# Half of one 2 MB weight load issued as sixteen eight-partition transfers in a float32 decoder layer with 32 experts

### Which function is being tuned?

```python
def expert_block(args):
    e, toks = args
    xt = h_pad[toks]
    gu = xt @ w_gate_up[e] + b_gate_up[e]          # (tokens, 1024) @ (1024, 2048)
    g = jnp.minimum(gu[:, 0::2], SWIGLU_LIMIT)
    u = jnp.clip(gu[:, 1::2], -SWIGLU_LIMIT, SWIGLU_LIMIT)
    act = (u + 1.0) * g * jax.nn.sigmoid(SWIGLU_ALPHA * g)
    return act @ w_down[e] + b_down[e]             # (tokens, 1024) @ (1024, 1024)
```

### What does the change do?

For expert 29 the first of the two down slots was filled by one transfer of 128 partitions x 16 KB. Now one transfer of 128 partitions x 8 KB brings its columns 0:2048, and sixteen transfers of eight partitions x 8 KB bring its columns 2048:4096. The sixteen count on a semaphore of their own, `narrow_full`, which TensorE waits for between r = 1 and r = 2. The bytes, their places and all other loads are the same.

```diff
+            def narrow_load(e, pos):
+
+                rows, place = rows_of_block(e, 2), place_of(pos)
+                sp.dma_start(place[:, 0:2048], rows[:, 0:2048]).then_inc(slot_full[pos], 16)
+                for p in range(0, P, 8):
+                    sp.dma_start(place[p:p + 8, 2048:4096], rows[p:p + 8, 2048:4096]).then_inc(narrow_full, 16)
...
                     for s in range(2):
                         sp.wait_ge(ring_used, freed + first + 4 + s)
-                        half_load(e - 1, KC // 2 + s, (first + 4 + s) % SLOTS)
+                        if e == NE - 2 and s == 0:
+                            narrow_load(e - 1, (first + 4) % SLOTS)
+                        else:
+                            half_load(e - 1, KC // 2 + s, (first + 4 + s) % SLOTS)
...
-            def down(s, arrival, pieces=None):
+            def down(s, arrival, second=None, count=0):
                 w, pos, turn = arrival
                 t.wait_ge(slot_full[pos], 16 * turn)
                 for r in range(4):
-                    if pieces is not None and r == 2:
-                        t.wait_ge(last_full, 16 * pieces)
+                    if second is not None and r == 2:
+                        t.wait_ge(second, count)
...
                     for s in range(2):
-                        down(s, down_place(level, q, j, s))
+                        if closes(q, j) and j == 2 * GE - 2 and s == 0:
+                            down(s, down_place(level, q, j, s), narrow_full, 256 * (level + 1))
+                        else:
+                            down(s, down_place(level, q, j, s))
...
-                down(1, last_down_place(level, 1), level + 1)
+                down(1, last_down_place(level, 1), last_full, 16 * (level + 1))
```

More of the change, by code:

```diff
@@ L309, in hybrid_layer @@
         rows_low = sem("rows_low")
-        ring_used, last_full = sem("ring_used"), sem("last_full")
+        ring_used, last_full, narrow_full = sem("ring_used"), sem("last_full"), sem("narrow_full")
         sel_ready, gather_done, xt_ready, sg_ready = (sem(n) for n in (
```

### What does the profiler show before the change?

One profiled execution on the slowest core, in us unless ns is written; L12 is line 12 of the kernel. 1 busy time (PEld: TensorE's weight loads), 2 busy tenths in 40 slices (PEclk: granted clock), 3 DMA queues, 4 the chain that ended last, 5 costly groups with the idle time before them and its releaser, 6 DMA issues.

```text
span 1252.1 us, 15273 instructions
## 1 busy us (share of the span) xinstructions
PE 1148.2 (92%) x6224; PEld 580.1 (46%) x6224; DVE 410.2 (33%) x761; ACT 249.7 (20%) x500; POOL 6.1 (0%) x25
## 2 busy tenths in 40 slices
PE   7999999999999999988988898889889889888996
PEld 6889888989633333333333333333333333333332
DVE  7742456577422223222222222222222222222213
ACT  6543455654300001000000000001000000000002
POOL 1000000000000000000000000000000000000000
PEclk9999999999999999999999999999999999999999
DMA  9744532228999999999999999999999999999994
GB/s 324 231 134 155 182 136 94 109 93 338 379 414 434 431 433 431 430 432 435 431 429 430 433 434 431 428 430 435 435 431 427 432 433 433 431 432 432 426 427 169
DMA packets 45579, 450.75 MB, mean 360 GB/s; under 512 B 10148, under 2 KB 11460, under 8 KB 30692
## 3 DMA queue, kind: packets, MB, share of 16 engines
q1 hardware_dynamic: 45508, 449.71, 86.4%
HBM read 448.64 MB, written 1.05 MB: 359 GB/s over the span
## 4 chain that ended last, share of the span: by engine, by line
PE 54%; DMA 41%; DVE 2%; issue 1%; ACT 1%; SPq 0%; DVEq 0%; ACTq 0%
DMA ring<-in_w_gate_up 22%; PE ps L2107 18%; DMA extra<-in_w_gate_up 12%; PE ps L2148 9%; PE ps L1643 5%; PE ps L1645 5%; PE ps L1644 5%; PE ps L2058 3%; DMA ring<-in_w_down 3%; DMA extra<-in_w_down 2%; DMA ring<-in_w_in 1%; PE ps L1746 1%; PE ps L2130 1%; PE ps L1898 1%; PE ps L1886 1%
## 5 line engine op out<-in xcount | busy, mean ns | idle before, releaser
L1483 DVE TENSOR_TENSOR xs<-ps,xs 128x1024 f32<-128x1024 f32 x64 | 78.2, 1224 | 539.5 <-PE ps L2058 539.5
L2107 PE MATMUL ps<-ring,hT 128*64 128x512 f32 x768 | 177.8, 602 | 29.5 <-DMA ring<-in_w_gate_up 28.1
L2107 PE MATMUL ps<-ring,mT 128*64 128x512 f32 x768 | 179.4, 606 | 24.3 <-DMA ring<-in_w_gate_up 21.4
L2148 PE MATMUL ps<-ring,early 128*64 128x512 f32 x768 | 170.5, 595 | 3.8 <-DMA ring<-in_w_down 3.3
L1006 ACT ACTIVATE early<-ps 128x512 f32<-128x512 f32 x32 | 19.1, 598 | 603.0 <-PE ps L2130 602.9
L2107 PEld LDWEIGHTS ps<-ring,hT 128*64 128x64 f32 x768 | 54.5, 137 | 142.3 <-issue 122.7
L2107 PEld LDWEIGHTS ps<-ring,mT 128*64 128x64 f32 x768 | 54.6, 138 | 138.7 <-issue 128.9
L2148 PEld LDWEIGHTS ps<-ring,early 128*64 128x64 f32 x768 | 53.3, 137 | 104.0 <-issue 99.9
L1643 PE MATMUL ps<-hT_high,ring_high 128*128 128x256 f32 x288 | 84.3, 293 | 1.2 <-PE ps L1645 0.9
L1644 PE MATMUL ps<-hT_low,ring_high 128*128 128x256 f32 x288 | 82.1, 285 | 0.0
L1645 PE MATMUL ps<-hT_high,ring_low 128*128 128x256 f32 x288 | 82.1, 285 | 0.0
(11 more groups left out here) (339 smaller groups left out, 1342.5 us busy)
## 6 DMA issues: line engine op xcount, KB each, us to landing
ring<-in_w_gate_up SPq DMA_DIRECT2D x39, 4096.0 KB, 30.2
ring<-in_w_down SPq DMA_DIRECT2D x19, 4096.0 KB, 29.8
extra<-in_w_gate_up SPq DMA_DIRECT2D x13, 4096.0 KB, 30.2
ring<-in_w_gate_up SPq DMA_DIRECT2D x18, 2048.0 KB, 14.7
extra<-in_w_down SPq DMA_DIRECT2D x7, 4096.0 KB, 29.7
ring<-in_w_in SPq DMA_DIRECT2D x11, 2048.0 KB, 8.2
ring<-in_w_down SPq DMA_DIRECT2D x9, 2048.0 KB, 30.6
extra<-in_w_gate_up SPq DMA_DIRECT2D x5, 2048.0 KB, 15.5
```

Of the source, the lines that this page charges most:

```text
L1483: v.tensor_tensor(xs[:, b, :], ps[:, bank:bank + 2, :].rearrange("p h n -> p (h n)"), xs[:, b, :], ALU.add).then_inc(signal, 1)
L2107: i = mm(ps[half, k, :], x_of[:, c, :], every_other(block, h), start=c == 0, stop=c == KC - 1)
L2148: i = mm(ps[half, 5, :], lhs, w[:, 1024 * r + 512 * h:1024 * r + 512 * h + 512], start=s == 0 and r == 0, stop=s == 1 and r == 3)
```

### How long did it take before?

| | |
|---|---|
| median of three runs | 1254.47 us |
| profiled execution, own time | 1253.8 us |
| its span | 1252.1 us |
| TensorE busy | 1148.2 us, 92% |
| VectorE, ScalarE busy | 33%, 20% |
| DMA over the span | 448.64 MB read, 359 GB/s |
| chain that ended last | TensorE 54%, DMA 41% |
| SyncE: issue of the two down slots of expert 29 | from 1162.92 us, 4.20 us from the first's start to the second's end |
| SyncE: issue of eight one-partition transfers of 1 KB (line 550) | 5.15 us together |

### What happened to the run time?

The kernel now needs 0.70% more time.

The kernel after took 1262.5 us (median of eight runs, 1259.1 to 1267.2) against 1254.5 us before (1251.7 to 1255.6): 1.0070 times as long, 95% interval 1.0054 to 1.0086, 8.0 us by the medians. The eight runs lie in two groups of four, 1259.1 to 1260.1 us and 1265.0 to 1267.2 us, with none between, so the median stands in a gap: one group lost about 5 us and the other about 11.

What follows compares the result with a forecast made beforehand. The prediction took DMA as the bound where the change acts. Eight late engines (2.45 us), half rate (2.45 us) and completions (1.0 us) summed to 5.9 us, giving 1260.4 us, range 1256.3 to 1270.0.

Steps and rivals of the forecast that it cites:

- DMA is the bound, and what is lost there arrives at the end: At expert 30's down slot, TensorE's last data wait: the changed load stands ahead in the queues, its cost arriving undiminished.
- Sixteen issues do not matter: Issuing the narrow loads: eight small ones took 5.15 us, so sixteen some 10 us, against a queue of over 30 us.
- Each narrow transfer runs on eight engines: Expert 29's narrow megabyte: assumed each eight-row transfer occupies the same eight of sixteen engines, one row each.
- These eight come 2.45 us late: Narrow megabyte on eight engines takes 4.9 us instead of 2.45, leaving them 2.45 us late for all later loads.
- Narrow transfers run at half the rate, 2.45 us: Transfers to few partitions run slower, about 229 GB/s; if half the narrow megabyte meets that, the eight lose another 2.45 us.
- Fifteen more completions, 1.0 us: Extra transfers in expert 29's slot: 0.07 us for each one more, about 1.0 us for fifteen.

### Why was the prediction right, and which of its terms were not?

The main cause of the 8.0 us is the place in SBUF that the narrow transfers make the DMA engines write to. While the change's eight-partition transfers are worked on, all packets of the stream slow down, also those of the ordinary loads behind them: of the 8 and 16 KB packets that began between 1184 and 1192 us, 172 of 173 were stretched (above 0.45 and 0.8 us), and the stretched packets took 0.56 us in the median instead of 0.31 (8 KB) and 0.94 us instead of 0.61 (16 KB). The engines stay busy (share 1.02) but the stream falls from 428 to 283 GB/s over 20 us. The number that shows it: with half of the megabyte loaded by eight narrow transfers, each to every fourth partition of a block of 32, the kernel took 1253.1 us (1.0004 of the kernel before) where they covered the partitions 0 to 63, and 1260.3 us (1.0064) where they covered 64 to 127, with the same bytes, number of engines, transfers and completions. With the low half in neighbours instead of spread it took 1257.8 us (1.0027). All three leave out the other half of the megabyte, worth 1.2 us at 428 GB/s, so beside the kernel before they may hide that much. That it is the writing and not the reading rests on a run in which sixteen narrow transfers read eight neighbouring rows of HBM each and wrote every fourth partition: as in the run that read spread rows too, its packets stayed fast for some 2 us, about the 2.5 us that the eight transfers to the partitions 0 to 63 take, and turned slow after that (1262.4 us against 1261.0). A run that reads the rows of the upper half into the lower partitions was not made.

The Trainium skill, "DMA: Bandwidth & Descriptors", section "The descriptor swizzle", says that in a transfer of 128 partitions the engines 0 to 7 write partitions 0 to 63 and the engines 8 to 15 the rest, each engine to one port; "SBUF — State Buffer", section "Door 1: The DMA port swizzle", has four neighbouring partitions share a port. The runs agree with that as far as they go: writes that keep to that division cost nothing (429 GB/s over 20 us), writes into the other half bring the stream to half its rate (210 GB/s at the lowest), and neighbours in the own half lie between (256 GB/s at the lowest). The trace names neither ports nor the engine of a packet, so both are the Trainium skill's and not shown here.

The prediction was slower by 5.9 us, 1260.4 us, in 1256.3 to 1270.0, with 0.84 for slower. Point by point:

- **DMA is the bound, and what is lost there arrives at the end: right.** The last landing that TensorE waits for moved from 1227.66 to 1239.37 us. Of the 11.7 us, 1.4 were a later arrival at the changed load and 10.3 arose in the stream.
- **Sixteen issues do not matter: right.** They took 5.7 us (10 had been allowed for), in front of a queue of over 30 us.
- **Each narrow transfer runs on eight engines: right,** shown by eight completions each: the profile has 128 small packets more for sixteen of them.
- **These eight come 2.45 us late: not borne out as a term.** With eight transfers of sixteen partitions, which use all sixteen engines evenly, the kernel still took 1261.9 us. Against that the change's 1262.5 us leaves 0.6 us by the medians, with runs of the change on both sides, and the intervals of the two overlap; the last landings of the two profiled executions differ by 2.0 us. So it is somewhere from nothing to 2 us. A possible reason can be read in the trace: the engines are not in step even before. Of one ordinary 2 MB load of the kernel before, eight engines report between 1192.9 and 1195.1 us and the other eight between 1199.2 and 1203.2. With narrow rows in the partitions 0 to 63 alone, each transfer to every fourth of a block of 32, 48 of their 64 completions had come by 1186.4 us and the last sixteen came from 1189.9 to 1192.4, so six of the eight engines that take them seem to be early ones with time to spare.
- **Narrow transfers run at half the rate, 2.45 us: right mechanism, mis-sized term.** It had been read from three bias loads of 32 rows that drained at 229 GB/s; their 8 KB packets took 0.64 us in the median around 291 us, the same stretching, so the rate was read rightly. The prediction gave the slowdown to the eight engines and to their half megabyte. It falls on all sixteen and on whatever they carry at the time: 3.3 MB were not moved in time, 7.8 us, and the stretched packets give 8.0 us per engine.
- **Fifteen more completions, 1.0 us: too large.** It is sixteen more transfers, 1.1 us by the same reckoning. Eight more completions on each of eight engines, with the narrow rows in the partitions 0 to 63 alone and spread, cost nothing that can be measured (1.0004, 0.9991 to 1.0016), though the half megabyte left out may hide a little. The completion packets themselves took 9 ns each there and 14 ns in the change (medians), so sixteen of them take an engine 0.2 us.
- **Not foreseen: TensorE's clock.** In the profiled execution sixteen matmuls on the chain took 5.35 us instead of 3.65, 1.7 us. The granted clock, which was 1.00 there before, was 0.83 from 1240 to 1250 us: part of the stretch was granted 1.2 GHz instead of 2.4. TensorE had waited 2.18 us for the landing just before, against 1.15 us before the change. An earlier one of the kind (again 5.35 us, from 1209.07 us, after 2.67 us of waiting) does not stand in the chain of waits, which ran through DMA at that time. With the sixteen narrow transfers spread over every fourth partition of all 128 (1261.0 us) no such stretch fell behind the last wait, and the loss was there without it.

The lateness of the eight engines and the completions, 2.45 and 1.0 us, were too large and partly made up for the half rate, which was 5 us short; that the sum, 5.9 against 8.0 us, came out better than its parts is luck.

What stays open: why an engine that writes where it usually does not slows the packets of the engines that do not share its partitions. With two engines left in their narrow rows to the partitions 64 to 127 the stream was still at 210 to 275 GB/s. Sharing of a partition group by two engines would explain two or four slow engines, not all. Not separated either is whether engines slow down because they write outside the partitions that are theirs in a transfer of 128 or because several engines crowd on the same ones: each kernel whose packets were stretched has both. Open is also why the runs of the kernel after fall into two groups, 1259.1 to 1260.1 and 1265.0 to 1267.2 us, while those of the kernel before spread over 3.9 us. Only one of the upper group has a trace; the sizes taken from it (3.3 MB, 10.3 us) may be smaller in the lower group.

### What carries over to other kernels?

In a stretch bound by DMA, keep transfers at all 128 partitions and cut them, where they must be cut, along the columns: the same megabyte as one transfer of 128 partitions x 8 KB cost nothing measurable (1.0010, 0.9992 to 1.0028), as sixteen of eight partitions it cost 8.0 us. Reckon the price of such a transfer in the time for which the engines work on it beside other loads, since here it brought their rate down to half as well as its own. Being narrow is not the fault by itself: eight transfers that each wrote every fourth partition of a block of 32, within the partitions 0 to 63, cost nothing measurable (1.0004). Small transfers to few partitions are thus better placed where no large stream runs beside them, which no run here tried; a busy share of 1.0 beside a low GB/s is how to find them in a profile.

### What did the runs show of the hardware that was not expected?

- The rate of the whole stream fell to 210 GB/s, half of 428, while at most eight, and at times two, of sixteen engines wrote narrow rows to the partitions 64 to 127.
- The sixteen engines work on one load at different times: their completions of a 2 MB load, which takes 4.9 us at 428 GB/s, were spread over 10.3 us in the kernel before (1192.9 to 1203.2 us).
- An issue can block. Behind the sixteen narrow transfers SyncE's issue of a gate and up load took up to 5.1 us instead of 0.33 (minimum, median and maximum in ns, from the view of the ring's instructions of the kernel after):

```profile
L577 SPq DMA_DIRECT2D ring<-in_w_gate_up x6: 327/339/5106, 1144.5 to 1186.3; - x6
```

The load landed 37 us after that issue had ended, and the DMA engines stayed at a busy share of 1.0, so no cost of it shows here.
